# A two-layer attention trunk: the last key block of the second layer's heads written as one 256-column matmul, and the last output block in two halves

## What was changed

In layer B, all heads but the last take layer A's form for the last key block: `last_key_block` writes it into bank 4 (`S_BANK + 2`), which also holds scores. ScalarE's `read_last` copies it out behind the SiLU calls of the head, and VectorE's `gate` adds the two halves first. The last block of the final projection is done in two halves of 256 columns, the second one in bank 0, with residual, squares and root in two parts as well. Two warm-up matmuls fewer run at the start, and two `split_o` calls of layer A move by one head. Cut to its core:

```diff
-WARM, WARM_BANK = 11, 7
+WARM, WARM_BANK = 9, 7
...
+def last_bank(n):
+    return T_BANK + 2 if n < HEADS else S_BANK + 2
...
+            def last_key_block(n, high, low):
+                cols = slice(T_OFF[QB - 1], COLS)
+                out = ps[:, last_bank(n), 0:2 * P]
+                pe.matmul(out, high, pT_both[:, :, cols], start=True, stop=False)
+                return pe.matmul(out[:, 0:P], low, pT_hi[:, cols], start=False, stop=True)
...
             def output_of_pair(n):
...
-                for j in range(QB):
+                for j in range(QB - 1):
...
-                    last = pe.matmul(out, low, pT_hi[:, cols], start=False, stop=(j == QB - 1))
-                last.then_inc(o_done, 1)
+                    pe.matmul(out, low, pT_hi[:, cols], start=False, stop=(j == QB - 2))
+                pe.wait_ge(scores_read, n * QB + QB)
+                vs = slice((QB - 1) * P, SEQ)
+                last_key_block(n, pair_hi[:, head, vs], pair_lo[:, head, vs]).then_inc(o_done, 1)
...
             def scores(n, hi, lo, r):
...
+                    if n > HEADS and S_BANK + i - 1 == last_bank(n - 1):
+                        pe.wait_ge(last_read, n)
...
             def last_out_projections(layer):
...
+                    if layer and m == M_ORDER[-1]:
+                        for t in heads:
+                            last = rows_block(t, m, False, t == HEADS - 1, part=slice(0, FEATURES // 2))
+                        last.then_inc(y_done, 1)
+                        pe.wait_ge(residual_ready, KT + M_ORDER.index(LAST_BANK) + 1)
+                        for t in heads:
+                            last = rows_block(t, m, t == heads[0], t == HEADS - 1, part=slice(FEATURES // 2, FEATURES),
+                                              to=ps[:, LAST_BANK, 0:FEATURES // 2])
+                        last.then_inc(y_done, 1)
+                        return
...
             # ScalarE, head_b
                 if hd % 2:
                     silu(n, hd - 1, tile + 2)
+                if hd % 2 and hd < HEADS - 1:
+                    silu(n + 1, hd, tile + 3)
+                if hd:
+                    read_last(n)
                 if hd < HEADS - 1:
                     if hd % 2:
-                        silu(n + 1, hd, tile + 3)
                         act.preload_act_table(ACT.Exp)
...
             # VectorE
             def gate(n, row):
                 dve.wait_ge(o_done, n + 1)
-                if n < HEADS:
+                if n < 2 * HEADS - 1:
                     dve.wait_ge(last_read, n + 1)
                     end = ps[:, T_BANK, (QB - 1) * P:SEQ]
                     dve.tensor_tensor(end, end, last_high, ALU.add).then_inc(high_added, 1)
                     dve.wait_ge(high_added, n + 1)
                     dve.tensor_tensor(end, end, last_low, ALU.add).then_inc(low_parts_added, 1)
...
+            def very_last_residual():
...
+                dve.wait_ge(y_done, KT - 1 + KT)
+                dve.tensor_tensor(rows[:, 0:2, :], sums[:, 0:2, :], h[:, 3:5, tokens], ALU.add).then_inc(residual_ready, 1)
+                dve.tensor_tensor(rows[:, 2:4, :], sums[:, 2:4, :], h[:, 5:7, tokens], ALU.add).then_inc(half_added, 1)
+                dve.wait_ge(half_added, 1)
+                dve.wait_ge(y_done, KT - 1 + KT + 1)
+                part = slice(FEATURES // 2, FEATURES)
+                dve.tensor_tensor(out_parts[:, KT - 1, part], ps[:, LAST_BANK, 0:FEATURES // 2], out_parts[:, KT - 1, part],
+                                  ALU.add).then_inc(residual_ready, 1)
```

More of the change, by code:

```diff
@@ L79 @@
 FEATURES = D_MODEL // 2
+LAST_BANK = 0
 S_BANK, T_BANK = 2, 5
@@ L204, in build @@
         top8 = sb("top8", [P, QB - 1, 8])
-        last_high, last_low = score[:, 0:P], score[:, P:2 * P]
-        last_sums, root_bias = top8[:, 0, :], top8[:, 1, 0:QB]
+        last_both = score[:, SEQ:SEQ + 2 * P]
+        last_high, last_low = last_both[:, 0:P], last_both[:, P:2 * P]
+        last_sums, very_last_sum, root_bias = top8[:, 0, :], top8[:, 1, 0:1], top8[:, 2, 0:QB + 1]
         x_landed = [sem(f"x_landed{m}") for m in range(KT)]
@@ L232, in build @@
         h_rows_ready, gain_rows_landed = sem("h_rows_ready"), sem("gain_rows_landed")
+        half_added = sem("half_added")
         root_bias_ready, rows_gained, last_gained = sem("root_bias_ready"), sem("rows_gained"), sem("last_gained")
@@ L484, in output @@
                     if n < HEADS and j == QB - 1:
-                        out = ps[:, T_BANK + 2, 0:2 * P]
-                        pe.matmul(out, high[:, vs], pT_both[:, :, cols], start=True, stop=False)
-                        last = pe.matmul(out[:, 0:P], low[:, vs], pT_hi[:, cols], start=False, stop=True)
+                        last = last_key_block(n, high[:, vs], low[:, vs])
                         continue
@@ L504, in out_block, with rows_block @@
                 return pe.matmul(out, w_lo[:, g % SLOTS, blk], hi, start=False, stop=final)
-            def rows_block(t, bank, first, final):
+            def rows_block(t, bank, first, final, part=ALL, to=None):
                 g = G_OUT[1] + t
                 i, f = divmod(M_ORDER.index(bank), 2)
-                tokens, features = slice(i * P, (i + 1) * P), slice(f * FEATURES, (f + 1) * FEATURES)
-                out, hi, lo = ps[:, bank, :], o_his[t % 4], o_los[t % 4]
+                tokens, features = slice(i * P, (i + 1) * P), slice(f * FEATURES + part.start, f * FEATURES + part.stop)
+                out, hi, lo = ps[:, bank, part] if to is None else to, o_his[t % 4], o_los[t % 4]
                 pe.matmul(out, hi[:, tokens], w_hi[:, g % SLOTS, features], start=first, stop=False)
@@ L731, in square_part, with square_last @@
                                accum_out=last_sums[:, at:at + 1]).then_inc(squares_ready, 1)
-            def last_root(i):
[L734 to L737, removed]
+            def square_last():
+                for half, into in enumerate((last_sums[:, KT - 1:KT], very_last_sum)):
+                    part = slice(half * FEATURES // 2, (half + 1) * FEATURES // 2)
+                    act.wait_ge(residual_ready, KT + KT + half)
+                    act.activation(out_squares[:, KT - 1, part], out_parts[:, KT - 1, part], ACT.Square,
+                                   accum_out=into).then_inc(squares_ready, 1)
+            def last_root(i):
+                final = i == QB - 1
+                act.wait_ge(squares_ready, KT + 2 * i + 2 + final)
+                act.wait_ge(root_bias_ready, i + 1 + final)
+                act.activation(root_turned[:, i:i + 1], very_last_sum if final else last_sums[:, 2 * i + 1:2 * i + 2], ACT.Sqrt,
+                               scale=1.0 / D_MODEL, bias=root_bias[:, i + final:i + final + 1]).then_inc(root_ready, 1)
             def scale_part(at):
@@ L754, in last_norm @@
                         scale_part(2 * i - 1)
-                    square_part(2 * i + 1)
+                    if i < QB - 1:
+                        square_part(2 * i + 1)
+                    else:
+                        square_last()
                     last_root(i)
@@ L835, in read_last @@
                     act.wait_ge(low_parts_added, n)
-                act.activation(score[:, 0:2 * P], ps[:, T_BANK + 2, 0:2 * P], ACT.Copy).then_inc(last_read, 1)
+                act.activation(last_both, ps[:, last_bank(n), 0:2 * P], ACT.Copy).then_inc(last_read, 1)
             def turned_hi(n):
@@ L1039, in last_residual @@
                                       ALU.add).then_inc(residual_ready, 1)
+            def very_last_residual():
+                i, bank = QB - 1, M_ORDER[-1]
+                tokens = slice(i * P, (i + 1) * P)
+                rows = out_parts[:, KT - 1, :].rearrange("p (b c) -> p b c", c=P)
+                sums = ps[:, bank, :].rearrange("p (b c) -> p b c", c=P)
+                dve.wait_ge(y_done, KT - 1 + KT)
[6 more added lines that the diff above has]
+                                  ALU.add).then_inc(residual_ready, 1)
             def last_inverse(i):
@@ L1056, in last_rows @@
                                           ALU.add).then_inc(root_bias_ready, 1)
-                    last_residual(at)
-                dve.wait_ge(residual_ready, 2 * KT)
+                    if at < KT - 1:
+                        last_residual(at)
+                    else:
+                        very_last_residual()
+                dve.wait_ge(squares_ready, 2 * KT)
+                dve.wait_ge(root_bias_ready, QB)
+                dve.scalar_tensor_tensor(out=root_bias[:, QB:QB + 1], in0=last_sums[:, KT - 1:KT], scalar=1.0 / D_MODEL,
+                                         in1=root_bias[:, QB - 1:QB], op0=ALU.mult, op1=ALU.add).then_inc(root_bias_ready, 1)
+                dve.wait_ge(residual_ready, 2 * KT + 1)
                 dve.wait_ge(gain_rows_landed, 16)
@@ L1301, in head_a @@
                     invert(hd - 2)
+                if hd == HEADS + 1:
+                    split_o(0, 0)
```

(4 more changed lines are left out.)

## The program it belongs to

```python
h = x
for layer, mixer in enumerate((dsa_mixer, dilated_mixer)):
    u = rmsnorm(h, norm_g[layer])          # h * rsqrt(mean(h*h) + eps) * g
    # mixer: q, k, v, z = split(u @ w_in); o = softmax(masked q @ k.T * scale) @ v, per head
    #        returns (o * silu(z)) @ w_out
    h = h + mixer(u)
return rmsnorm(h, final_g)
```

## The kernel as it stood

| what | value |
|---|---|
| time, median of 3 runs (lowest to highest) | 926.62 us (926.34 to 926.74) |
| the profiled execution's own time | 925.72 us |
| its span in the profile | 923.9 us |
| TensorE matmuls (PE) busy | 916.1 us (99%), 4747 instructions |
| VectorE (DVE) busy | 640.8 us (69%), 1428 instructions |
| ScalarE (ACT) busy | 431.1 us (47%), 791 instructions |
| GpSimd (POOL) busy | 551.4 us (60%), 413 instructions |
| mean granted TensorE clock | 0.998 |
| the chain that ended last | PE 95%, DVE 2%, POOL 1% |
| named waits of TensorE longer than 0.1 us, whole span | 1.1, 0.5, 0.2 and 0.2 us |

### One profiled run, no edit

The page is one execution under the profiler, slowest core; times in us unless marked ns, Lnnn a source line. Parts: engine busy times, 40 slices in busy tenths (PEclk is TensorE's granted clock), DMA queues, the critical chain, the costliest instruction groups (busy, mean ns, idle before and its releaser), DMA issues.

```text
span 923.9 us, 13252 instructions
## 1 busy us (share of the span) xinstructions
PE 916.1 (99%) x4747; PEld 792.8 (86%) x4747; DVE 640.8 (69%) x1428; ACT 431.1 (47%) x791; POOL 551.4 (60%) x413
## 2 busy tenths in 40 slices
PE   9999999999999999999999999999999999999997
PEld 8898888888888888888898898989898898988886
DVE  7898898677777751147878686878778686875213
ACT  6765333455555643253443445442543435454335
POOL 2776544555655544457666776667666677674544
PEclk9999999999999999999999999999999999999999
DMA  9322322111111123222222222221222222222422
GB/s 334 136 95 74 123 101 92 46 46 64 52 46 46 55 83 114 92 91 70 91 93 92 91 70 68 93 91 70 72 89 92 92 76 68 86 92 70 137 68 92
DMA packets 24113, 81.99 MB, mean 89 GB/s; under 512 B 2672, under 2 KB 2928, under 8 KB 24048
## 3 DMA queue, kind: packets, MB, share of 16 engines
q1 hardware_dynamic: 23760, 80.62, 26.0%
q10 hardware_dynamic: 288, 0.52, 0.2%
HBM read 79.04 MB, written 2.10 MB: 88 GB/s over the span
## 4 chain that ended last, share of the span: by engine, by line
PE 95%; DVE 2%; POOL 1%; issue 0%; DMA 0%; ACT 0%; DVEq 0%; ACTq 0%; POOLq 0%
PE ps L360 17%; PE ps L362 17%; PE ps L361 17%; PE ps L395 3%; PE ps L394 3%; PE ps L393 3%; PE ps L512 3%; PE ps L514 3%; PE ps L513 3%; PE ps L502 3%; PE ps L504 3%; PE ps L503 3%; PE ps L458 2%; PE ps L445 2%; PE ps L446 2%; PE ps L447 2%
## 5 line engine op out<-in xcount | busy, mean ns | idle before, releaser
L1466 POOL TENSOR_TENSOR w_lo<-w_raw,w_hi 128x1024 fp32r<-128x1024 f32 x136 | 328.7, 2423 | 172.9 <-ACT w_hi L715 172.1
L360 PE MATMUL ps<-u_hi,w_hi 128*128 128x512 f32 (+1 forms) x712 | 275.6, 387 | 0.3 <-POOL w_lo L1466 0.2
L362 PE MATMUL ps<-u_hi,w_lo 128*128 128x512 f32 (+1 forms) x712 | 274.5, 386 | 0.0
L361 PE MATMUL ps<-u_lo,w_hi 128*128 128x512 f32 (+1 forms) x712 | 274.3, 385 | 0.0
L360 PEld LDWEIGHTS ps<-u_hi,w_hi 128*128 128x128 f32 x712 | 133.6, 188 | 26.2 <-DVE u_lo L1068 0.6
L362 PEld LDWEIGHTS ps<-u_hi,w_lo 128*128 128x128 f32 x712 | 133.6, 188 | 26.0
L361 PEld LDWEIGHTS ps<-u_lo,w_hi 128*128 128x128 f32 x712 | 133.7, 188 | 25.3
L715 ACT ACTIVATE w_hi<-w_raw 128x1024 fp32r<-128x1024 f32 x136 | 141.8, 1054 | 28.3 <-DMA w_raw<-weights 18.7
L1247 DVE STREAM_TRANSPOSE bias_a<-neg_s 32x320 f32<-32x320 f32 x240 | 120.6, 503 | 25.2 <-POOL neg_s L1513 22.1
L823 ACT ACTIVATE probs<-neg_s,neg_max 128x128 f32<-128x128 f32 (+3 forms) x128 | 70.5, 552 | 51.8 <-DVE neg_max L1229 51.8
L1523 POOL TENSOR_TENSOR pT_both<-bias_a,pT_both 128x896 fp32r<-128x896 f32 (+1 forms) x30 | 46.6, 1574 | 70.5 <-ACT pT_both L843 70.5
(11 more groups left out here) (226 smaller groups left out, 1741.5 us busy)
## 6 DMA issues: line engine op xcount, KB each, us to landing
w_raw<-weights SPq DMA_DIRECT2D x136, 512.0 KB, 3.3
gated<-x_rows SPq DMA_DIRECT2D x4, 512.0 KB, 8.1
h<-x_turned SPq DMA_DIRECT2D x7, 256.0 KB, 6.0
out<-gated SPq DMA_DIRECT2D x6, 256.0 KB, 2.0
w_raw<-weights SPq DMA_DIRECT2D x4, 256.0 KB, 5.0
table<-rope_tables SPq DMA_DIRECT2D x2, 512.0 KB, 7.4
neg_s<-weights SPq DMA_DIRECT2D x1, 512.0 KB, 7.1
table<-last_gains SPq DMA_DIRECT2D x1, 512.0 KB, 4.2
```

The costliest lines, as they stand in the source:

```text
L360: pe.matmul(out, w_hi[:, g % SLOTS, blk], u_hi[:, k, tokens], start=(at == 0), stop=False)
L361: pe.matmul(out, w_hi[:, g % SLOTS, blk], u_lo[:, k, tokens], start=False, stop=False)
L362: last = pe.matmul(out, w_lo[:, g % SLOTS, blk], u_hi[:, k, tokens], start=False, stop=(at == KT - 1))
L1466: pool.tensor_tensor(w_lo[:, g % SLOTS, :], w_raw[:, g % 2, :], w_hi[:, g % SLOTS, :].bitcast(F32), ALU.subtract).then_inc(w_lo_ready, 1)
```

## Expected

TensorE was taken to bound layer B; stalls of 11.4 us in all, less 1.2 us saved, gave about +10 us: 936.5 us, 80% range 929.5 to 940.5, with 0.83 for slower by over 0.2%.

## Timing with the edit

The kernel now needs 0.84% more time.

| | time, us | span of the profiled run, us |
|---|---|---|
| before, median of 6 | 926.50 (926.34 to 926.78) | 923.9 |
| after, median of 6 | 934.27 (933.9 to 935.09) | 932.0 |

The ratio is 1.0084, 95% interval 1.0071 to 1.0097: 7.8 us slower. The granted TensorE clock is 0.998 in both profiles.

The account below looks back on a forecast made before the run.

Parts of the forecast that it names:

- The late mask: Layer B, VectorE: the mask after an odd head comes about 1.4 + 1.1 = 2.5 us later, behind copy and additions.
- Where TensorE pays: Layer B, even heads: TensorE stalls at the load for the values, which need GpSimd's second weight split.
- The size of the stall: Layer B, TensorE: about 1.8 us in six even heads and 0.6 us in the first, 11.4 us in all.
- 0.8 us of slack: Even head, layer B: GpSimd's second weight split ends at 734.52, TensorE loads for the values at 735.29.
- The saving: Layer B's last key block: 0.29 us becomes 0.22 us, 0.07 us in each of 15 heads, about 1.05 us.
- The halved ending: End of the kernel: some 0.15 us gained, estimated from half-width additions and squares.
- The other side: Layer B: ScalarE and VectorE catch up before GpSimd's split, only the saving is left, 925.4 us; no chance of its own.

## Looking back

### Why the prediction was right, and where its terms were off

The forecast was 936.5 us, about 10 us more than before; measured are 934.27 us, 7.8 us more. The main cause: VectorE adds the last block's two halves, once ScalarE has copied them out, ahead of a head's gate, and the gate stands ahead of the next head's mask. So all that hangs on the mask comes later, down to GpSimd's split of the weights, until TensorE has to wait in six even heads, where its `values` need the low parts of two weight tiles. With the gate alone moved behind the mask, and all else of the change kept, the kernel took 923.63 us instead of 934.27; with only the copy and the additions put into the kernel before, it took 935.32 us instead of 926.52.

- **The late mask (right).** The forecast was that the mask after an odd head comes 2.5 us later: about 1.4 us for copy, additions and their place behind the second SiLU, and 1.1 us because that SiLU is itself late from the even head. The trace has the mask 3.39 us after the first score matmul instead of 0.93: 2.46 us. After an even head it is 1.28 us. With the copy ahead of the second SiLU the mask after an odd head starts 2.25 us after that matmul, 1.14 us sooner, and the kernel took 927.99 us: that is the second part. The Trainium skill says of ScalarE, VectorE and GpSimd that their queues are strictly first in, first out (PSUM — Partial Sum Buffer, Engine vs sequencer instructions); the trace agrees: the mask starts 0.94 us after the first score matmul when the gate stands behind it in VectorE's list, and 3.39 us when the gate stands ahead.
- **Where TensorE pays (right in sum, incomplete in place).** The forecast put the stall at the values alone, for want of GpSimd's second weight split. In the changed kernel most of it shows earlier: the last score block, which waits for ScalarE to copy out the shared bank, starts 0.92 us later than by its usual step, and the values then start 0.26 us later than by theirs. With only the copy and the additions put into the kernel before, where the copy reads another bank and TensorE doesn't wait for it, the six intervals stay at 27.4 us, all of the wait then at the weight split. It is one lateness, met in more than one place.
- **The size of the stall (too large).** The forecast was 1.8 us in six even heads and 0.6 us in the first; by its own terms, 2.5 us late less 0.8 us of slack, the 1.8 should have been 1.7. The six intervals grew by 1.28 us each, which is 1.40 us of waiting (each stop also makes the next step of TensorE some 0.06 us longer) less 0.12 us saved by the block: the split ends 2.31 us later, not 2.5, and its slack in most heads is 0.9 us, not the 0.8 read from one head (11.63 us against a load at 12.54). In the first even head, interval 26.23 us against 26.14, nearly all was covered.
- **The last head (not forecast).** It costs 0.9 us (26.42 us against 25.52). Before, GpSimd's low part of the keys is ready 0.37 us ahead of the scores there, against 1.3 us after other odd heads, and the late mask uses that up.
- **The saving (too small, and not all of it kept).** The forecast of 0.07 us for each block was priced from the scores' first block, 0.16 + 0.06 us. The new block takes 0.12 + 0.06 = 0.18 us where nothing waits, against 0.29: 0.11 us in each of 15 heads. With the gate behind the mask the kernel is 1.93 us faster than with the old block (923.63 against 925.56), 0.13 us a head. In the changed kernel itself the block saves nothing in six odd heads: TensorE waits 0.12 us right behind it for GpSimd's low part of the keys, one more place where the late mask is met.
- **The rest.** The halved ending: the last matmul starts 0.27 us later after the last head's first score matmul (92.02 us against 91.75), and the span ends 0.32 us sooner behind it (5.79 us against 6.11), so 0.06 us is gained; the forecast was 0.15. The forecast passed over layer A, whose last interval between heads fell from 11.14 to 10.22 us. Before, one scaling of 256 columns on GpSimd took 1.43 us instead of 0.48 while VectorE did the two subtractions of `split_o` beside it, and TensorE waited 0.54 us for the probabilities; with the two calls moved by one head, a scaling beside them is slow again (1.56 us instead of 0.69), where the profile names no wait of TensorE. The interval is 11.16 us with only the copy and the additions put into the kernel before, and 10.22 to 10.29 us in the three profiles with the calls moved; their move was not run by itself. That this gain and the last head's loss, both missed by the forecast, cancel is luck.
- **The other side** was that ScalarE and VectorE catch up ahead of the weight split, 925.4 us. They don't: the gaps of VectorE's list ahead of an odd head's gate are waits for others on the same chain, such as 3.07 us for the first SiLU, as long after the change as before, and they move along with it.

In spans: -0.4 us up to layer B, 0.0 for the first pair, 6 x 1.28 = +7.7 us, +0.9 us for the last head, -0.1 us at the end: +8.1 us, as measured (932.0 - 923.9).

### What to carry to other kernels

A saving on the busiest engine is worth its price only if the work that it hands to others doesn't stand ahead, in their lists, of work that the same engine will soon wait for: follow the late instruction to the first point where the busy engine needs its result, and take the slack there from several rounds, not one. Where a new step isn't urgent, put it behind the urgent one in the list; here that one move turns a loss of 0.84% into a gain of 0.28%. And a wait that the profile names may only be the first place where a lateness is met: here, with the copy reading another bank, TensorE waited for no copy, and the interval between heads stayed at 27.4 us.

### What the runs showed that I had not expected

- Three fp32r matmuls of 128 columns start 0.06, 0.11 and 0.12 us apart; one of 256 and one of 128 take 0.12 and 0.06 us. In the old block two of the three cost as much as one of 256 columns.
- The start differs between executions. In two kernels with the same instructions up to there, the first score matmul of layer A starts at 162.60 and at 163.49 us; with two warm-up matmuls fewer it starts at 162.91 to 163.25. Differences of half a microsecond between single profiles at the start tell nothing of the warm-up.
